# Loads of x in pairs behind units 4 and 8, and b_out accumulated at units 9 to 15 of the next tile

## What was changed

The four loads of the next tile's x behind unit 3 become two behind unit 4 and two behind unit 8. The accumulations of b_out no longer follow the stores of y1; those for the blocks of the tile before are issued behind units 9, 11, 13 and 15. The work and the bytes stay the same.

```diff
@@ SyncE
         for what, i, b in l0:
-            if what == "unit" and b == 3 and i + 1 < NT0:
+            if what == "unit" and b in (4, 8) and i + 1 < NT0:
                 if i == 0:
-                    e.wait_ge(*mm.of(("gb", 0, 3)))
-                for nb in TILE_BLOCKS[i + 1]:
+                    e.wait_ge(*mm.of(("gb", 0, b - 1)))
+                for nb in (TILE_BLOCKS[i + 1][:2] if b == 4 else TILE_BLOCKS[i + 1][2:]):
                     load_x(nb)
@@ GpSimd
-            if what in ("n1T", "n1w") and b >= 4:
-                if b - 3 < LATE_BIAS:
-                    add_bias(b - 3)
+            if what == "unit" and i and b in (9, 11, 13, 15):
+                for nb in TILE_BLOCKS[i - 1][(b - 9) // 2:(b - 7) // 2]:
+                    if 1 <= nb < LATE_BIAS:
+                        add_bias(nb)
```

## The computation

```python
def even_mixer(y, ...):                       # layer 0
    u_a, gate_b, gate_c, h_c, z = split(y @ w_in)
    a = einsum(causal_multiscale_pool(u_a), w_pool) * pool_scale
    cu = gate_c * h_c
    v = conv_w[2] * cu + conv_w[1] * shift_right(cu, 1) + conv_w[0] * shift_right(cu, 2)
    out = concatenate([a, gate_b * v]) * silu(z)
    return out @ w_out

def odd_mixer(y, ...):                        # layer 1
    q, k, v, z = split(y @ w_in + b_in)
    attn = sliding_window_gqa_sinks(rotary(q), rotary(k), v, sinks)
    return (attn * silu(z)) @ w_out + b_out

h = x
h = h + even_mixer(rms_norm(h, g[0]), ...)
h = h + odd_mixer(rms_norm(h, g[1]), ...)
return rms_norm(h, final_norm_g)
```

## Baseline

| | us |
|---|---|
| median of 3 runs | 1565.59 |
| lowest of the runs | 1559.61 |
| profiled execution, its own time | 1560.51 |
| its span, on the slowest core (core 5) | 1558.9 |
| spans of the eight cores | 1541.6 to 1558.9 |
| PE busy on core 5 | 1443.0 (93%) |
| DVE, ACT, POOL busy | 859.9, 708.6, 573.6 |
| one h<-x_ext load, from issue to landing, median | 13.4 |
| one h1d<-rowc accumulation, from issue to landing, median | 10.2 |

### Its profile

One profiled execution on the slowest core, in us unless ns is written; L12 is line 12 of the kernel. 1 busy time (PEld: TensorE's weight loads), 2 busy tenths in 40 slices (PEclk: granted clock), 3 DMA queues, 4 the chain that ended last, 5 costly groups with the idle time before them and its releaser, 6 DMA issues.

```text
span 1558.9 us, 29836 instructions; the slowest of 8 cores (1541.6 to 1558.9 us)
## 1 busy us (share of the span) xinstructions
PE 1443.0 (93%) x8424; PEld 706.8 (45%) x8424; DVE 859.9 (55%) x1597; ACT 708.6 (45%) x1398; POOL 573.6 (37%) x943
## 2 busy tenths in 40 slices
PE   3989999979999999999999899898987999999974
PEld 2444444434444444444445644444443554554442
DVE  3345555435455445464564546326656676776774
ACT  4234333324333333343432433235665667777662
POOL 2312221322331321321422322125655566566454
PEclk9999999999999999999999999999999999999997
DMA  9994312561461541621704354367777875776532
GB/s 168 176 182 69 103 38 48 87 97 49 78 105 48 89 95 48 96 88 48 138 6 102 103 102 82 127 193 130 143 180 164 194 163 161 205 162 163 156 95 82
DMA packets 158408, 177.84 MB, mean 114 GB/s; under 512 B 112312, under 2 KB 122264, under 8 KB 154536
## 3 DMA queue, kind: packets, MB, share of 16 engines
q1 hardware_dynamic: 149608, 134.12, 34.8%
q0 software_dynamic: 8208, 41.42, 18.0%
q10 hardware_dynamic: 432, 0.41, 0.1%
HBM read 122.27 MB, written 67.78 MB: 122 GB/s over the span
## 4 chain that ended last, share of the span: by engine, by line
PE 74%; DMA 10%; issue 5%; ACT 4%; DVE 4%; POOL 2%; SPq 1%; ACTq 0%; DVEq 0%; POOLq 0%
PE ps L645 37%; PE ps L725 15%; PE ps L741 11%; PE ps L823 5%; DMA y1s<-ybuf 3%; PE ps L789 3%; DMA y1s<-wpl 2%; DMA y1d<-y1s 2%; PE ps L652 1%; ACT P L830 1%; ACT L830 1%; DMA qd<-qs 1%; DMA XP<-Kc 1%; PE ps L809 1%; PE ps L807 1%
## 5 line engine op out<-in xcount | busy, mean ns | idle before, releaser
L645 PE MATMUL ps<-yT,we 128*128 128x512 bf16 (+1 forms) x3456 | 698.0, 364 | 18.4 <-DVE SU L970 11.8
L645 PEld LDWEIGHTS ps<-yT,we 128*128 128x128 bf16 x3456 | 323.9, 99 | 382.7 <-issue 28.9
L741 PE MATMUL ps<-yL,w 128*128 128x512 bf16 (+1 forms) x1096 | 253.2, 383 | 1.2 <-ACT zg L830 1.2
L725 PE MATMUL ps<-wo,big 128*128 128x512 bf16 x1056 | 231.6, 381 | 0.2 <-issue 0.2
L830 ACT ACTIVATE P<-ps,nm 128x128 bf16<-128x128 f32 x512 | 145.1, 372 | 72.5 <-DVE nm L973 72.2
L1303 POOL TENSOR_TENSOR big<-SW,SZ 128x512 bf16<-128x512 f32 (+1 forms) x72 | 99.3, 1379 | 201.2 <-DVE SW L970 196.6
L970 DVE TENSOR_TENSOR h<-ps,h 128x512 f32<-128x512 f32 x130 | 89.2, 686 | 144.9 <-PE ps L725 134.5
L725 PEld LDWEIGHTS ps<-wo,big 128*128 128x128 bf16 x1056 | 103.2, 98 | 124.2 <-issue 4.1
L741 PEld LDWEIGHTS ps<-yL,w 128*128 128x128 bf16 x1096 | 104.1, 99 | 119.5 <-issue 10.0
L973 DVE SCALAR_TENSOR_TENSOR SZ<-SU,cstt,SZ 128x512 f32<-128x512 f32 (+1 forms) x144 | 101.9, 708 | 76.6 <-ACT SZ L830 55.4
L1158 DVE COPY_PREDICATED ps<-msk,ps 128x512 f32<-128x512 int32 x128 | 88.3, 689 | 75.0 <-PE ps L789 74.2
(11 more groups left out here) (108 smaller groups left out, 1578.2 us busy)
## 6 DMA issues: line engine op xcount, KB each, us to landing
h<-x_ext SPq DMA_DIRECT2D x33, 512.0 KB, 13.4
h1d<-h SPq DMA_DIRECT2D x32, 512.0 KB, 3.4
h1d<-rowc POOLq DMA_DIRECT2D x32, 512.0 KB, 10.2
h<-h1d SPq DMA_DIRECT2D x32, 512.0 KB, 4.8
out<-h SPq DMA_DIRECT2D x32, 512.0 KB, 3.4
y1d<-y1s SPq DMA_DIRECT2D x33, 256.0 KB, 6.6
yL<-y1d SPq DMA_DIRECT2D x33, 256.0 KB, 4.6
we<-wB POOLq DMA_DIRECT2D x8, 1024.0 KB, 17.0
```

The source lines that it names most:

```text
L645: r = e.matmul(out=ps[:, b, 0:n], lhsT=wk[:, kc, :], rhs=src(kc), start=kc == 0, stop=kc == 7)
L725: r = e.matmul(out=ps[:, bk, :], lhsT=big[:, kc, 128 * st:128 * st + 128], rhs=wo[:, kc, 512 * nh:512 * nh + 512], start=o == 0, stop=o == 15)
L741: r = e.matmul(out=ps[:, b, 0:n], lhsT=wk[:, kc, :], rhs=src(kc), start=kc == 0, stop=kc == 7)
```

## Forecast, written ahead of the run

TensorE was taken to pace layer 0. Core 5 loses 11.8 us, core 0 at 1554.8 us sets the span: 4.1 us gain plus 1.5 us for chance turns 1565.59 into 1560 us, 8 in 10 between 1549 and 1567 us.

## On the chip

Run time stayed within half a per cent, down by 0.48%.

The kernel with the change takes 1559.32 us (median of 42 runs) against 1569.64 us for the kernel before (42 runs, of which 1565.59 us was the median of the first three). The ratio is 0.9952, 95% interval [0.9939, 0.9966]: 0.5% faster, about 7.5 us. "Before" and "after" stand for the two kernels in what follows. The profiled execution took 1560.33 us and its slowest core, now core 3, spans 1558.8 us. Medians over all runs contain some executions in which one die ran at a lower clock; the ratios leave those out.

What follows compares the result with a forecast made beforehand.

Steps and rivals of the forecast that it cites:

- The sum: Slowest core: core 5 falls from 1558.9 to 1547.1 us, core 0 at 1554.8 us sets the span, gain 4.1 us.
- an allowance for chance in the median of before: Whole kernel: some 1.5 us taken off the 1565.59 us of before, beside the 4.1 us gain, to reach 1560 us.
- the chain of the long wait: Layer 0 near 300 us: DMA traffic stretches a y1 transpose to 19.20 us; VectorE waits, then TensorE, 8.4 us.
- little of it shows at the end: End of kernel: core 0, waiting only 0.3 us, still ends at 1555.1 us against 1558.9 us of core 5.
- nearly all of the 11.8 us to go on core 5: Layer 0, core 5: TensorE's waits behind VectorE, 11.8 us in three places, nearly all vanish.
- no new wait should arise: Units 9 to 15: queues are free of y1 transposes, and GpSimd's 0.9 us per accumulation issue fits its idle time.
- The other side: Tiles 1 to 6: later accumulations hit end-of-tile transposes or delay x pairs, 6 x 8.4 = 50 us, 1616 us; slower by over 2%: 0.02.

## Review

### Why the prediction was right, and where three of its steps missed

The measured median of 1559.32 us lies beside the predicted 1560 us, and the ratio of 0.9952 is within 2%, as forecast. The sum gave 4.1 us from the trace and the measured gain is 7.5 us, so the figure was right in kind and short in size. That 1560 us and 1559.32 us lie so close is partly luck: 1.5 us of the forecast was an allowance for chance in the median of before, and effects of 2 to 4 us in the mean core that the sum left out, won at the start and near 850 us and paid in the tiles, offset each other in part.

**The main cause.** The change gains by two things of about equal size, as far as the runs can tell. With two of the four loads of tile 0 held back, the pooling weight lands earlier and TensorE starts its output projections 3.9 us earlier in the mean of the cores. With the accumulations moved, the transposes of y1 are no longer stretched, and the slowest core ends 3.9 us earlier in the mean of the executions. With the loads of tile 0 alone changed the kernel took 0.9979 of the time before [0.9960, 0.9998]; with the accumulations alone moved it took 0.9972 [0.9951, 0.9992]; the product is 0.9951, and the whole change measured 0.9952. The run with all loads in pairs and the accumulations left in place measured 0.9994 [0.9964, 1.0024], less gain than tile 0's loads alone, within the noise; so the sizes of the halves are rough.

**Right: the chain of the long wait.** The prediction said that accumulations and loads in flight stretch the DMA transposes of y1, that VectorE waits for one in program order, and that TensorE stands behind it. Before, VectorE waited 51.6 us for transposes on core 5 and TensorE 11.8 us behind VectorE; with the change neither wait is left on any core. Before, the longest DMA on y1s took 19.2 to 23.5 us on every core; with the change 4.3 to 4.9 us. Adding a copy of 512 KB behind each accumulation of the kernel before lengthened it to 26.9 to 36.5 us and cost 3.1%, and with only the accumulations moved it fell to 6.0 to 8.9 us. With all loads in pairs but the accumulations left, it was still 10.5 to 19.3 us and one core still lost 8.0 us. So both contribute, and the accumulations most. The Trainium skill, "DMA: Bandwidth & Descriptors", section "Issuing engines are not separate DMA queues", says that DMAs from the scalar, sync and gpsimd engines run on the same 16 DMA engines and interleave; the runs agree, since transposes issued by SyncE grow with traffic issued by GpSimd.

**Right in size, not in its account: little of it shows at the end.** The prediction argued that core 0, which hardly has the wait, would then set the span, 4.1 us below core 5. It passed over core 2, which has no such wait either and stood only 3.1 us below core 5, at 1555.8 us. Over all executions the slowest core fell from 1561.5 to 1557.6 us with the accumulations alone moved, 3.9 us, close to the 4.1 us of the sum. But the other cores were not left as they were. The mean core stayed at 1549.8 us (1549.6 before) because a gain and a cost of the same size meet in it. On the profiled executions, TensorE's waits behind VectorE for late transposes and an idle time near 850 us came to 4.6 us per core before and 1.0 us with the change. The idle time is 0.7 to 1.0 us in the mean of the cores in all four profiled kernels with moved accumulations, and 3.1 to 3.9 us in the three that leave them in their old place. The prediction has no term for it, and its cause stays open: with a further copy of 512 KB behind each accumulation it was about 1 us too. The cost that takes the 3.6 us back is that of the new place, below.

**Missed: the start.** The prediction's sum has one term, "nearly all of the 11.8 us to go on core 5", and takes every other core as unchanged. It looked at no stretch before 150 us. In tile 0 the four loads of x, 2 MB, go out at about 60 us, while the weights are still coming: on core 2 TensorE waited 4.9 us for a pooling weight and then ran the fold at a granted clock of 0.86, 9.20 us in place of 7.64 us. With two of the four held back until unit 8, the first output projection starts at 130.9 us in the mean of the cores in place of 134.8 us. Six of the eight cores gain 2.9 us or more by this, the two that had lost little before gain 0.5 and 1.5 us; since most cores gain, most of it reaches the end. With tile 0's loads alone changed it started at 129.2 us, with everything but them changed at 134.1 us, on the same chip; the slowest core fell by 3.3 us with them alone (1561.5 to 1558.2 us).

**Missed: "no new wait should arise".** The prediction weighed the 0.9 us of issuing an accumulation against GpSimd's idle time, which is ample. But at units 9 to 15 the time lies on a chain: GpSimd copies the last 16 columns of history for the next pooling unit, and VectorE's scan waits for that copy. GpSimd and VectorE of core 6 after (start us, us, what, idle before and what ended it):

```profile
230.22 0.97 POOL L1249 DMA_DIRECT2D h1d<-rowc  x1 [0.33 <-issue]
230.89 0.78 POOL L1286 COPY SU<-ucar 128x16 f32<-128x16 f32 x1
```
```profile
231.84 1.29 DVE L1068 TENSOR_TENSOR_SCAN SW<-SU,wcar 128x512 f32<-128x512 f32 x1 [0.21 <-POOL SU L1286]
```

The copy ends at 230.89 + 0.78 = 231.67 us, and the scan starts right behind it. Before, the same scan started without a wait:

```profile
233.00 1.28 DVE L1068 TENSOR_TENSOR_SCAN SW<-SU,wcar 128x512 f32<-128x512 f32 x1
```

In the tile behind it, at 343.67 us, the scan again waits 0.21 us for the copy, and the product that follows waits 0.73 us for another small copy of GpSimd, in place of 0.42 us. The delays leave the last product of a tile late for the output projection, 2.4 us in five tiles, on every core; how they add up to that was not followed step by step. With the accumulations behind units 5 to 8 in place of 9 to 15, everything else as in the change, the tiles took 856.5 us in place of 860.2 us and the kernel 0.9913 of the time before [0.9890, 0.9936]. So the place of the accumulations cost 3.7 us in the tiles, 0.2%; the ratios differ by 0.4%, and no run shows where the rest of that comes from. That edit moved the transfers along with the issuing. For the issuing as the cause speak the rows above and that the wait is the same 2.3 or 2.4 us on every core.

**The other side.** The strongest way to a slower kernel was that the later accumulations would run into the transposes at the end of each tile, 6 x 8.4 us. It didn't happen: with the change VectorE of no core waits for a transpose of y1 between 150 and 880 us. That such a meeting is dear, the run with more traffic shows, at 61.0 us on one core.

What stays open: layer 1, which the change does not touch, took 556.1 us before and 557.9 us after in the mean, and 555.8 to 560.2 us in the runs with other edits; the profiles give no cause for this. The two halves of the gain are known to about 3 us either way.

### What to carry to other kernels

When the metric is the slowest of several cores, look at the spread of the cores as well as at their mean: a rare wait on one core is worth what separates it from the next, while a few us at the start, where most cores lose them, count nearly in full. A mean core that stands still can hide a gain and a cost of the same size, so count the waits on every core, and not on the slowest alone. Before adding work to an engine that is mostly idle, look at what waits for its next instruction, not at its busy share: with accumulations that take GpSimd 0.9 us each to issue, the tiles took 860.2 us when these stood between pooling units and 856.5 us when they stood behind units 5 to 8. A prefetch that isn't needed yet is not free while the first weights are still on their way.

### What was not expected of the hardware

- A transpose or store of 256 KB on y1s lands in 2.0 to 4.9 us with the change. It took up to 23.5 us when four loads and four accumulations of 512 KB could fall beside it, and up to 36.5 us with four more copies, but by very different amounts on different cores and executions: spans of 1543.4 to 1619.0 us from one program in one execution.
- Near 850 us TensorE shows an idle time of up to 5.8 us before (3.1 us in the mean of the cores), for which the profile names no releaser ("issue"), and 2.3 us at most after (1.0 us in the mean). Core 2 before, in the short tile:

```profile
855.64 10.59 PE L645 MATMUL ps<-yT,we 128*128 128x128 bf16 x131 [5.80 <-issue]
```

In that stretch four loads of x took 15.9 us each and an accumulation 16.3 us; after, the loads took 8.3 us and the idle time on the same core was 1.42 us. With all loads as in the change and the accumulations as before it was up to 7.4 us. Five packets of the instruction queues lie in the same 24 us before, and five after. Late instructions behind the data traffic are a possible cause, which was not tried, and more traffic alone does not bring it: with a copy of 512 KB behind each accumulation the idle time was 3.2 us at most.
